# A gate tile between the turns of the two halves of h2, and a weight split moved from GpSimd to VectorE

### What does this kernel compute?

```python
h = h + jnp.concatenate([y_pool, y_mla], axis=-1) @ w_out[l]
g = rms_norm(h, ffn_norm_g[l])                 # h: 1024 x 1024, 128 rows per core
h = h + (jax.nn.silu(g @ w_gate[l]) * (g @ w_up[l])) @ w_down[l]   # D_FF = 2816
```

### What was edited?

TensorE runs the first gate tile between the four turns of h2's first half and the four of the second. VectorE makes the low parts of k = 0 to 3 before it adds the second half of h2. The low part of the third tile (T_FFN + 2) is made by VectorE, behind the second half's low parts and ahead of the sum of squares, and no longer by GpSimd. ScalarE's program is not changed.

```diff
-ON_POOL = (*range(T_POOL + 1, T_FFN), T_FFN + 1, T_FFN + 2)
+ON_POOL = (*range(T_POOL + 1, T_FFN), T_FFN + 1)
...
             split_lo(T_FFN)
-            for half in range(2):
+            def add_x(half):
 
                 c = slice(512 * half, 512 * (half + 1))
                 d.wait_ge(*((mixed_out, 1) if half == 0 else (w_used, T_OUT + 4)))
                 d.tensor_tensor(h2[:, c], ps[:, MIXED_BANKS[half], :], x_own[:, c], ALU.add).then_inc(h2_ready, 1)
-            for k in range(KT):
-                d.wait_ge(g_hi_ready, k + 1)
...
+            def g_low(half):
+                for k in range(4 * half, 4 * half + 4):
+                    d.wait_ge(g_hi_ready, k + 1)
...
+            add_x(0)
+            g_low(0)
+            add_x(1)
+            g_low(1)
+            split_lo(T_FFN + 2)
             d.wait_ge(h2_sq_done, 2)
...
-            for half in range(2):
+            def turn_h2(half):
                 pe.wait_ge(h2_ready, half + 1)
...
+            turn_h2(0)
             for n in range(T_FFN, N_TILES):
...
                 last.then_inc(w_used, 1)
+                if n == T_FFN:
+                    turn_h2(1)
```

More of the change, by code:

```diff
@@ L1232, in _ @@
                 d.tensor_tensor(h2[:, c], ps[:, MIXED_BANKS[half], :], x_own[:, c], ALU.add).then_inc(h2_ready, 1)
-            for k in range(KT):
-                d.wait_ge(g_hi_ready, k + 1)
-                d.scalar_tensor_tensor(out=gT_lo[:, k, :], in0=ps[:, H2_BANKS[k % 4], 0:P],
-                                       scalar=cols[:, C_FFN + k:C_FFN + k + 1], in1=gT_hi[:, k, :].bitcast(F32),
-                                       op0=ALU.mult, op1=ALU.subtract).then_inc(g_lo_ready, 1)
+            def g_low(half):
+                for k in range(4 * half, 4 * half + 4):
+                    d.wait_ge(g_hi_ready, k + 1)
+                    d.scalar_tensor_tensor(out=gT_lo[:, k, :], in0=ps[:, H2_BANKS[k % 4], 0:P],
+                                           scalar=cols[:, C_FFN + k:C_FFN + k + 1], in1=gT_hi[:, k, :].bitcast(F32),
+                                           op0=ALU.mult, op1=ALU.subtract).then_inc(g_lo_ready, 1)
+            add_x(0)
[3 more added lines that the diff above has]
+            split_lo(T_FFN + 2)
             d.wait_ge(h2_sq_done, 2)
```

### What did one profiled run look like?

How to read it: one execution, slowest core, us unless ns; L and a number is a source line. 1 busy time by engine, 2 the same in 40 slices (tenths; PEclk the granted TensorE clock), 3 DMA queues, 4 the chain that set the end, 5 groups by cost and what they waited for, 6 DMA issues and landing times.

```text
span 261.2 us, 3662 instructions; the slowest of 8 cores (257.6 to 261.2 us)
## 1 busy us (share of the span) xinstructions
PE 243.6 (93%) x1405; PEld 212.5 (81%) x1405; DVE 176.3 (68%) x243; ACT 164.3 (63%) x209; POOL 67.8 (26%) x66
## 2 busy tenths in 40 slices
PE   7499999999389999889999998999999999999995
PEld 7499999868168997789999886778888888888983
DVE  1559994957956555574335117998996987969872
ACT  2658987759437433547576439796956929749350
POOL 1000080252992563200663365800000000000000
PEclk9779999999959999958999999999999999999999
DMA  6999999273010000799841849899999999999002
GB/s 155 310 319 332 309 347 288 89 190 139 0 40 1 3 0 0 217 286 325 302 161 35 290 161 302 257 316 311 314 340 345 333 331 338 350 325 317 6 0 80
DMA packets 9600, 55.93 MB, mean 214 GB/s; under 512 B 1344, under 2 KB 1600, under 8 KB 4080
## 3 DMA queue, kind: packets, MB, share of 16 engines
q1 hardware_dynamic: 9552, 55.67, 65.4%
q0 software_dynamic: 32, 0.03, 0.2%
HBM read 55.18 MB, written 0.52 MB: 213 GB/s over the span
## 4 chain that ended last, share of the span: by engine, by line
PE 76%; DMA 10%; POOL 4%; POOLq 3%; ACT 3%; DVE 2%; SPq 1%; issue 1%; ACTq 0%
PE ps L1281 19%; PE ps L1283 19%; PE ps L1282 19%; PE ps L1548 6%; DMA x_raw<-in_x 6%; DMA w_raw<-in_w 4%; PE ps L1528 4%; POOLq L176 3%; PE ps L1422 2%; PE ps L1507 1%; PE ps L1510 1%; ACT w_hi L690 1%; POOL w_raw L617 1%; PE ps L1511 1%; PE ps L1646 1%; PE ps L1325 1%
## 5 line engine op out<-in xcount | busy, mean ns | idle before, releaser
L973 DVE TENSOR_TENSOR w_lo<-w_raw,w_hi 128x2048 fp32r<-128x2048 f32 x31 | 69.4, 2286 | 7.0 <-ACT w_hi L690 7.0
L690 ACT ACTIVATE w_hi<-w_raw 128x2048 fp32r<-128x2048 f32 (+2 forms) x43 | 72.1, 1721 | 2.0 <-issue 2.0
L648 POOL TENSOR_TENSOR w_lo<-w_raw,w_hi 128x2048 fp32r<-128x2048 f32 (+1 forms) x8 | 33.6, 4201 | 33.9 <-ACT w_hi L690 33.9
L1281 PE MATMUL ps<-w_hi,gT_hi 128*128 128x512 f32 (+1 forms) x96 | 36.6, 381 | 0.3 <-POOL w_lo L648 0.3
L1282 PE MATMUL ps<-w_lo,gT_hi 128*128 128x512 f32 (+1 forms) x96 | 36.1, 376 | 0.0
L1283 PE MATMUL ps<-w_hi,gT_lo 128*128 128x512 f32 (+1 forms) x96 | 36.0, 375 | 0.0
L1281 PEld LDWEIGHTS ps<-w_hi,gT_hi 128*128 128x128 f32 x96 | 18.0, 188 | 4.2 <-POOL w_lo L648 0.7
L1283 PEld LDWEIGHTS ps<-w_hi,gT_lo 128*128 128x128 f32 x96 | 18.0, 188 | 3.5
L1282 PEld LDWEIGHTS ps<-w_lo,gT_hi 128*128 128x128 f32 x96 | 18.1, 188 | 3.3
L1281 PE MATMUL ps<-w_kv_hi,x_hi 128*128 128x288 f32 (+1 forms) x64 | 19.1, 299 | 0.3 <-DVE x_lo L1001 0.3
L1548 PE MATMUL ps<-v,probT 128*128 128x96 f32 x144 | 19.0, 271 | 0.0
(11 more groups left out here) (207 smaller groups left out, 558.5 us busy)
## 6 DMA issues: line engine op xcount, KB each, us to landing
w_raw<-in_w SPq DMA_DIRECT2D x39, 1024.0 KB, 10.7
x_rows<-in_x_rows SPq DMA_DIRECT2D x7, 512.0 KB, 7.7
w_raw<-in_w SPq DMA_DIRECT2D x3, 768.0 KB, 18.3
x_raw<-in_x SPq DMA_DIRECT2D x2, 1024.0 KB, 15.6
w_kv_raw<-in_w_kv SPq DMA_DIRECT2D x2, 576.0 KB, 7.9
x_raw<-in_x SPq DMA_DIRECT2D x1, 1104.0 KB, 22.5
w_kvb_raw<-in_w_kvb SPq DMA_DIRECT2D x1, 1024.0 KB, 25.0
x_raw<-in_x SPq DMA_DIRECT2D x1, 576.0 KB, 7.4
```

What stands on the lines that cost most here:

```text
L648: pool.tensor_tensor(w_lo[s][:, 0:w], w_raw[s][:, 0:w], w_hi[hi_slot(n)][:, 0:w].bitcast(F32), ALU.subtract).then_inc(w_lo_on_pool, 1)
L690: last = a.activation(w_hi[hi_slot(n)][:, c], w_raw[s][:, c], ACT.Copy, scale=gain)
L973: last = d.tensor_tensor(w_lo[s][:, 0:w], w_raw[s][:, 0:w], w_h[:, 0:w].bitcast(F32), ALU.subtract)
L1281: pe.matmul(out, l_h, r_h, start=first, stop=False)
```

### How fast was the old version?

| what | value |
|---|---|
| time, median of 3 runs | 263.07 us (262.79 to 273.51) |
| the profiled execution's own time | 262.96 us |
| its span, slowest core (7) | 261.2 us (257.6 to 261.2 over the cores) |
| TensorE, VectorE, ScalarE, GpSimd busy | 93%, 68%, 63%, 26% of the span |
| first product of the first, third and fourth tile of the network | 162.81, 168.91, 171.79 us |
| one low part of 128x2048 on VectorE, on GpSimd | 2.29, 4.20 us (mean) |
| VectorE's sum of squares ready | 168.90 us |
| granted TensorE clock, 153 to 262 us | 1.00 |

### What was predicted before the run?

TensorE was taken to set the time from h2 on, so a shift of the fourth tile's first product, 171.79 to about 172.6 us, moves the end equally: 263.07 + 0.8 = 263.9 us, range 262.8 to 264.8.

### Faster or slower?

Change in run time: +0.41%.

The median of 20 runs of the changed kernel is 263.83 us (263.02 to 279.7). Against the kernel before, run beside it, the ratio is 1.0041 with a 95% interval of 1.0022 to 1.0060: slower by about 1.1 us, far less than 2%. Eleven of the 20 runs of the kernel before (272 to 278 us) and one of the changed kernel's (279.7 us) were disturbed executions with a lower clock on a die, so the ratio leaves them out, and the median of before over all runs, 272.44 us, is not used: the nine others have a median of 262.79 us.

The account below looks back on a forecast made before the run.

Parts of the forecast that it names:

- The forecast of slower: Whole kernel: the fourth tile starts 0.8 us later, giving 263.9 us; slower by over 2% has a chance of 0.02.
- the start of the first gate tile: TensorE's first gate tile, no longer behind the second half's turns: products start near 161.75 instead of 162.81 us, gaining 1.0 us.
- ScalarE's chain: Second half's high parts at 164.85 us, fourth tile's split at 166.5, table load to 169.7, root to 169.95.
- The third tile: VectorE's split takes about 2.3 us, 166.4 to 168.7; the tile starts at 168.8 against 168.91, the 1.0 us lost.
- The way to the other side: ScalarE's chain runs 0.9 us shorter, the fourth tile follows the third at 171.6 us; kernel 262.9 us, no slower.

### Why was the prediction right in its mechanism, and where it was off?

**The forecast of slower, by 0.8 us to 263.9 us.** The measured median is 263.83 us, the ratio 1.0041 (1.0022 to 1.0060), and the part of the time behind h2 grew by 0.87 us on every core. The direction held, and so did the mechanism. The size held less well than the two totals suggest: 0.8 us was added to 263.07 us, the middle of three runs of the kernel before, but its undisturbed runs lie at 262.79. A base 0.3 us too high and a cost that was put 0.1 to 0.3 us too low gave the right total, and that is luck. The ratio's middle, 1.1 us, is 0.2 us above what the trace finds behind h2; its interval holds both, and no cause is claimed for the rest.

**The main cause.** Each tile needs a high part, which ScalarE makes, and a low part, here VectorE's; TensorE waits for the low part. TensorE runs twelve products of the first gate tile before it turns h2's second half. ScalarE, in program order, gets that half 2.4 us later (high parts at 165.21 - 0.11 instead of 162.67 us), and with it the squares, the fourth tile's split, the load of the root's table and the root. VectorE can take the reciprocal only then, and the low part of the fourth tile stands behind the reciprocal. TensorE starts that tile at 172.72 - 0.11 instead of 171.79 us and has no slack afterwards. Three runs show it: with the order changed and the third tile left on GpSimd the stretch from h2's first add to the output's last add was as long as with the whole change, 99.15 us against 99.16, and 98.29 before; with the reciprocal put behind the fourth tile's low part it fell to 98.26; with ScalarE's split of the fourth tile put into its new idle time ahead of the second half it fell to 98.33.

**The step that failed: the start of the first gate tile, and what it gains.** The prediction let its products start at 161.75 us, a gain of 1.0 us. They started at 162.05 - 0.11 = 161.94, a gain of 0.87. The term that was mis-sized is the time from the start of the first low part to the first product: about 0.2 us were counted, and it took 0.50 (161.55 to 162.05), of which 0.36 are the low part itself and 0.14 lie between it and the product. The trace of the kernel before had that price: the second half's first turn waited for the same low part, and came 0.48 us after its start, 161.54 to 162.02:

```profile
162.02 1.01 PE L1621 MATMUL ps<-ident,h 128*128 128x128 f32 x4 [0.69 <-DVE gT_lo L1235]
```

Nor was the gain whole: the turns of the second half, 0.35 us, came behind the tile now, so the second tile's first product was only 0.54 us earlier (165.25 - 0.11 = 165.14 instead of 165.68). The delay went on down ScalarE's chain: the second half's high parts came at 165.10 and not 164.85, the table load ended at 169.95 and not 169.7. It did not reach the end, because another term was too large: from the load's end to the split's start took 0.33 us (170.06 to 170.39) where 0.55 had been allowed, although before it had been 0.32 from the root's start to the split's (169.09 to 169.41). Last, 170.25 and 2.25 add up to 172.5, where 172.6 was written; the fourth tile started at 172.61. That the times agree so closely there is luck again: errors of 0.1 to 0.3 us with opposite signs.

**The third tile.** That moving its split to VectorE would only move the wait was right: TensorE started it at 168.88 (168.99 - 0.11), forecast 168.8, before 168.91. TensorE waits for a VectorE that had itself waited 2.34 us for the late second half.

**What the prediction did not price: the two parts against each other.** The prediction gave one sum for TensorE's new order and the moved split. The runs show that the moved split by itself shortens the stretch to 97.68 us (ratio 0.9968, 0.9950 to 0.9985), that the new order by itself lengthens it to 99.15, and that both together give 99.16, not the 98.5 that adding 0.86 and -0.61 to 98.29 would give. Each part acts on one of two things for which the root waits: the moved split brings VectorE's sum forward, the order puts ScalarE's load back. The later of the two counts, so once the load is late, the earlier sum is worth nothing. The moved split by itself also ends TensorE's wait at the third tile. No run parts that from the earlier sum, but before, the fourth tile's low part ended at about 171.7 us (169.41 + 2.29), just ahead of its first product at 171.79, so without the earlier root the fourth tile could hardly have come sooner.

**The way to the other side** was that ScalarE's chain might be 0.9 us shorter than added up. It was not, but a run with ScalarE's split of the fourth tile moved ahead of the second half's high parts made the root 0.8 us earlier and was 0.83 us shorter behind h2, so that was the right thing to doubt.

**Why GpSimd's split had held the sum.** Before, the sum of squares, one element per partition, lasted 4.38 us, until 168.86 us, just as GpSimd's second split ended (159.37 + 9.48 = 168.85):

```profile
159.37 9.48 POOL L648 TENSOR_TENSOR w_lo<-w_raw,w_hi 128x2048 fp32r<-128x2048 f32 x2 [3.66 <-ACT w_hi L690]
...
164.48 4.38 DVE L1239 TENSOR_TENSOR ms_h<-ss_h 128x1 f32<-128x1 f32 x1 [0.26 <-ACT gate L913]
```

With TensorE's order alone changed it began at 165.20, lasted 1.97 us, to 167.17, and GpSimd's splits ended at 157.69 + 9.46 = 167.15:

```profile
157.69 9.46 POOL L648 TENSOR_TENSOR w_lo<-w_raw,w_hi 128x2048 fp32r<-128x2048 f32 x2 [3.67 <-ACT w_hi L690]
```

With no GpSimd split beside it, it took 0.14 or 0.15 us. The Trainium skill says in "SBUF — State Buffer", section "SBUF: two separate sides", that VectorE's operation with two SBUF inputs and a GpSimd operation that reads SBUF take a shared port pair as an exclusive lock, held for the whole instruction. By that rule the sum, which began after GpSimd's second split, had to wait for its end, and the two traces agree, to 0.02 us. That is why the moved split is a gain here as long as the load is early.

### What carries over to other kernels?

Filling an idle time of the bottleneck engine with work moved forward puts back whatever it stood in front of: follow that work through the other engines' programs to the next place where the bottleneck waits for it. Here the first gate tile began 0.87 us earlier and the fourth tile 0.82 us later, because a split that does not need the root stood behind it in VectorE's program. Where an operation waits for several chains, price two parts of a change together by the later chain, not by adding what each is worth alone; and before moving work, look whether the operation that waits longest has to stand ahead of the one that the bottleneck needs.

### What did the runs show of the hardware?

A two-input VectorE operation of one element per partition took 0.15 us by itself and 4.38 us while GpSimd split a tile, until that split's end. In contrast, VectorE's operations with one operand in PSUM ran beside the same GpSimd work at their usual length: the add of h2's second half took 0.69 us during GpSimd's splits before, and so did the last add of the output, of the same shape, when GpSimd had nothing to do.

The switch of ScalarE's table to the root cost 1.28 us and little around it: in the changed kernel it began 0.01 us after the record of the split before it (166.84 + 1.93 = 168.77, load at 168.78), and the root's record began 0.01 us after its end. Elsewhere ScalarE's records overlap by about 0.1 us (166.74 + 0.22 = 166.96, next record at 166.84), so an estimate of the whole price is 1.4 to 1.5 us. The Trainium skill, "ScalarE: Activation LUTs", section "What ACT_TABLE_LOAD costs", gives about 1283 ns for the load and about 1380 ns more for a drain. The load agrees; a drain of that length does not show here, and the measurement decides.

From the first add of h2 to the last add of the output all eight cores of an execution agreed within 0.04 us, while they reached that add up to 4.1 us apart (155.70 and 159.78 us in one execution, 156.12 and 159.74 before). A change of 0.3% was plain in that stretch, where the whole time needed 20 runs to show it.
